# Four pairs of column groups by seven products, with two sums made by adding GpSimd transfers

## The diff under test

There are four folds per feed-forward stage instead of three, so three groups (0, 1 and 6) stay plain instead of five, and a stage has 45 units instead of 42. `RIGHT_SUM` and `FOUR_SUM` are no longer VectorE instructions: GpSimd issues a transfer from HBM that adds the right quarter into the tile of the upper one (the same quarter is also still loaded to its own tile), and a transfer from tile LEFT that adds into tile LOWER. The hand-written orders of the load queue, ScalarE, VectorE and TensorE are rewritten to fit.

```diff
-FU = 42
-FOLDS = 3
-FOLD_GROUPS = ((3, 4), (6, 7), (9, 10))
-
-FOLD_AT = ((7, 8, 10, 11, 12, 13, 14), (19, 20, 22, 23, 24, 25, 26), (31, 32, 34, 35, 36, 37, 38))
-PLAIN_GROUPS = (0, 1, 2, 5, 8)
+FU = 45
+FOLDS = 4
+FOLD_GROUPS = ((2, 3), (4, 5), (7, 8), (9, 10))
+
+FOLD_AT = ((4, 5, 6, 7, 8, 9, 11),
+           (14, 15, 13, 16, 17, 18, 20),
+           (25, 26, 27, 28, 29, 30, 32),
+           (35, 36, 34, 37, 38, 39, 41))
+PLAIN_GROUPS = (0, 1, 6)
...
+SUM_STEP = (1, 16, 1, 16)
...
# SyncE, load queue
                 if u in split_before:
                     sp.wait_ge(lo_ready, split_before[u] + 1)
+                if u in three_before:
+                    sp.wait_ge(fold_made[THREE_SUM], three_before[u] + 1)
...
                     if k:
-                        sp.wait_ge(fold_made[FOUR_SUM], fold_index(f, k))
+                        sp.wait_ge(fold_made[FOUR_SUM], 16 * fold_index(f, k))
                     load_quarter(LEFT, quarter(wg, 0, 256 * FOLD_GROUPS[k][0]))
...
# GpSimd
+            def add_right(f, k):
+
+                _, _, wu, _, _ = ffns[f]
+                pool.wait_ge(fold_landed[UPPER], 16 * (fold_index(f, k) + 1))
+                pool.wait_ge(fold_made[UPPER_SUM], fold_index(f, k) + 1)
+                pool.dma_start(quarters(UPPER), quarter(wu, 1, 256 * FOLD_GROUPS[k][0]), accum_op=ALU.add)\
+                    .then_inc(fold_made[RIGHT_SUM], 16)
+
+            def add_to_lower(f, k):
+
+                pool.wait_ge(fold_landed[LOWER], 16 * (fold_index(f, k) + 1))
+                pool.wait_ge(fold_made[THREE_SUM], fold_index(f, k) + 1)
+                pool.wait_ge(lo_ready, ffns[f][0] + FOLD_AT[k][1] + 1)
+                pool.dma_start(quarters(LOWER), quarters(LEFT), accum_op=ALU.add)\
+                    .then_inc(fold_made[FOUR_SUM], 16)
+
+            def fold_sums(f):
+                for k in range(FOLDS):
+                    add_right(f, k)
+                    add_to_lower(f, k)
...
-                pool.wait_ge(unit_used, ffns[2 + 2 * l][0] + UP_AT[8] + 1)
+                fold_sums(2 + 2 * l)
+                pool.wait_ge(unit_used, ffns[2 + 2 * l][0] + FOLD_AT[FOLDS - 1][5] + 1)
...
# VectorE
-                def right_sum(k):
-
-                    landed(k, RIGHT)
-                    dve.wait_ge(fold_made[UPPER_SUM], fold_index(f, k) + 1)
-                    dve.tensor_tensor(fold_raw[UPPER][:, :], fold_raw[UPPER][:, :], fold_raw[RIGHT][:, :], ALU.add)\
-                       .then_inc(fold_made[RIGHT_SUM], 1)
-
...
-                def four_sum(k):
-
-                    landed(k, LOWER)
-                    dve.wait_ge(fold_made[THREE_SUM], fold_index(f, k) + 1)
-                    dve.wait_ge(lo_ready, u0 + FOLD_AT[k][1] + 1)
-                    dve.tensor_tensor(fold_raw[LOWER][:, :], fold_raw[LEFT][:, :], fold_raw[LOWER][:, :], ALU.add)\
-                       .then_inc(fold_made[FOUR_SUM], 1)
...
# TensorE, order of a stage after its first group
                 gate(1)
                 up(1)
-                pe.wait_ge(prep_ready.sem, prep_ready.at(("rstd rows", f)))
-                down(0)
-                gate(2)
-                up(2)
                 first_product(0)
                 second_product(0)
-                down(1)
                 fifth_product(0)
                 sixth_product(0)
                 third_product(0)
                 seventh_product(0)
+                pe.wait_ge(prep_ready.sem, prep_ready.at(("rstd rows", f)))
+                down(0)
                 fourth_product(0)
-                down(2)
+                down(1)
                 turn_fold(0)
-                up(5)
-                gate(5)
-                down(3)
+                fifth_product(1)
                 first_product(1)
                 second_product(1)
-                down(4)
-                fifth_product(1)
                 sixth_product(1)
                 third_product(1)
                 seventh_product(1)
+                down(2)
                 fourth_product(1)
-                down(5)
+                down(3)
                 turn_fold(1)
-                up(8)
-                gate(8)
-                down(6)
+                up(6)
+                gate(6)
+                down(4)
                 first_product(2)
                 second_product(2)
-                down(7)
                 fifth_product(2)
                 sixth_product(2)
                 third_product(2)
                 seventh_product(2)
+                down(5)
                 fourth_product(2)
+                down(6)
+                turn_fold(2)
+                fifth_product(3)
+                first_product(3)
+                second_product(3)
+                sixth_product(3)
+                third_product(3)
+                seventh_product(3)
+                down(7)
+                fourth_product(3)
                 down_half(8, 0)
-                turn_fold(2)
+                turn_fold(3)
                 down_half(8, 1)
```

More of the change, by code:

```diff
@@ L35 @@
 AHEAD = RING - 1
-FU = 42
-FOLDS = 3
-FOLD_GROUPS = ((3, 4), (6, 7), (9, 10))
-FOLD_AT = ((7, 8, 10, 11, 12, 13, 14), (19, 20, 22, 23, 24, 25, 26), (31, 32, 34, 35, 36, 37, 38))
-PLAIN_GROUPS = (0, 1, 2, 5, 8)
+FU = 45
[6 more added lines that the diff above has]
+PLAIN_GROUPS = (0, 1, 6)
 PLAIN = {g: i for i, g in enumerate(PLAIN_GROUPS)}
 NP = len(PLAIN_GROUPS)
[L46 to L54, removed]
+GATE_AT = {0: 0, 1: 2, 6: 23}
+UP_AT = {0: 1, 1: 3, 6: 22}
+DOWN_AT = {0: 10, 1: 12, 2: 19, 3: 21, 4: 24, 5: 31, 6: 33, 7: 40, 8: 42, 9: 43, 10: 44}
+AFTER_FOLD = {6: 1}
+BEFORE_FOLD = {0: 1, 2: 6}
+SLOT_FREED = {g: g - 2 for g in range(2, NG)}
 FOLD_NAMES = {f"fold {k}": k for k in range(FOLDS)}
-SLOT_BEFORE = {0: None, 1: None, 2: 0, 5: 'fold 0', 8: 'fold 1'}
-FOLD_BEFORE = ((2, 1), ('fold 0', 5), (8, 'fold 1'))
+SLOT_BEFORE = {0: None, 1: None, 6: 'fold 1'}
+FOLD_BEFORE = ((0, 1), ('fold 0', 'fold 0'), (6, 'fold 1'), ('fold 2', 'fold 2'))
 LEFT, UPPER, LOWER, RIGHT = range(4)
 UPPER_SUM, RIGHT_SUM, THREE_SUM, FOUR_SUM = range(4)
+SUM_STEP = (1, 16, 1, 16)
 FOLD_TILE = {0: LEFT, 1: LOWER, 3: LEFT, 4: RIGHT, 5: UPPER, 6: LOWER}
@@ L452, in build @@
         in_ring = []
+        three_before, sum_units = {}, {}
         def plan_rings():
@@ L469, in plan_rings @@
                     split_before[u] = in_ring[r - RING]
+                    if in_ring[r - RING] in sum_units:
+                        three_before[u] = sum_units[in_ring[r - RING]]
+                if place == 2:
+                    sum_units[u] = len(sum_units)
                 in_ring.append(u)
@@ L775, in load_right @@
                     if k:
-                        sp.wait_ge(fold_made[RIGHT_SUM], fold_index(f, k))
                         sp.wait_ge(fold_made[THREE_SUM], fold_index(f, k))
@@ L787, in _ @@
                 load_gate(1)
+                load_left(0)
+                load_upper(0)
                 load_up(1)
[L789 to L792, removed]
                 load_lower(0)
-                load_upper(0)
                 load_right(0)
                 load_down(1)
[L797 to L801, removed]
+                load_down(0)
                 load_left(1)
                 load_upper(1)
-                load_down(4)
+                load_right(1)
                 load_lower(1)
-                load_down(5)
-                load_up(8)
-                load_gate(8)
+                load_down(2)
+                load_down(3)
+                load_up(6)
                 load_right(2)
                 load_upper(2)
-                load_down(6)
+                load_gate(6)
+                load_down(4)
                 load_left(2)
                 load_lower(2)
+                load_down(6)
+                load_down(5)
+                load_left(3)
+                load_upper(3)
+                load_right(3)
+                load_lower(3)
                 load_down(7)
@@ L927, in norm_halves, with quarters @@
                     power([(c + t, c + t + 1, D)], ("norm", j, t), head_squares)
+            def quarters(tile):
+                return fold_raw[tile][:, :].rearrange("p (c n) -> p c n", c=4)
+            def add_right(f, k):
[14 more added lines that the diff above has]
+                    add_to_lower(f, k)
             norm(0)
@@ L947, in _ @@
                 norm(3 + 4 * l)
+                fold_sums(l)
                 norm_halves(4 + 4 * l)
@@ L986, in _ @@
                 norm(11 + 3 * l)
+                fold_sums(3 + 2 * l)
             c = norm_column(15)
@@ L1211, in sum_rounded @@
                 def sum_rounded(k, place):
-                    act.wait_ge(fold_made[FOLD_SUM[place]], fold_index(f, k) + 1)
+                    act.wait_ge(fold_made[FOLD_SUM[place]], SUM_STEP[FOLD_SUM[place]] * (fold_index(f, k) + 1))
                     rounded(u0 + FOLD_AT[k][place])
@@ L1257, in ffn @@
                 up_cross_out(0)
+                quarter_rounded(0, 0)
+                gate_cross_out(1)
```

(205 more changed lines are left out.)

## The computation

```python
# first block: gate and up side by side in one matrix
h = rms_norm(x, g_ffn_pre[i])
gu = h @ w_gate_up[i]                                   # (256, 1024) @ (1024, 5632)
f = (jax.nn.silu(gu[..., :D_FF]) * gu[..., D_FF:]) @ w_down[i]

# second block
def swiglu(x, wg, wu, wd):                              # wg, wu (1024, 2816), wd (2816, 1024)
    return (jax.nn.silu(x @ wg) * (x @ wu)) @ wd
```

## Baseline

| | before |
|---|---|
| runs (us) | 1568.26, 1568.18, 1566.9; median 1568.18 |
| profiled execution: own time, span (us) | 1566.42, 1564.6 |
| PE busy | 1543.8 us (99%) |
| VectorE (DVE) busy | 1330.9 us (85%) |
| ScalarE (ACT) busy | 989.4 us (63%) |
| GpSimd (POOL) busy | 93.4 us (6%) |
| chain that ended last | PE 93%, DVE 4%, ACT 2%, issue 1% |
| granted TensorE clock | 0.999 |
| DMA | 270.84 MB; hardware queue of SyncE 48.8% of 16 engines, GpSimd's queue 1.7% |
| a 1 MB load of `raw`, issue to landing (median) | 5.0 to 5.5 us |
| a 1 MB load of `fold_raw` | 7.4 to 9.1 us |
| 430 to 460 us (inside a feed-forward stage) | PE busy 30.00, DVE 29.02, ACT 22.08 of 30.00 us |

### One profiled run, no edit

The page is one execution under the profiler, slowest core; times in us unless marked ns, Lnnn a source line. Parts: engine busy times, 40 slices in busy tenths (PEclk is TensorE's granted clock), DMA queues, the critical chain, the costliest instruction groups (busy, mean ns, idle before and its releaser), DMA issues.

```text
span 1564.6 us, 21205 instructions
## 1 busy us (share of the span) xinstructions
PE 1543.8 (99%) x8276; PEld 1278.9 (82%) x8276; DVE 1330.9 (85%) x1438; ACT 989.4 (63%) x1382; POOL 93.4 (6%) x184
## 2 busy tenths in 40 slices
PE   9999999999999999999999999999999999999998
PEld 7778888877888888888877888888888887788886
DVE  6869999787999989999658599998999766789997
ACT  7756666675666666666558466665655656666565
POOL 1000000040000000020030000000002003000000
PEclk9999999999999999999999999999999999999999
DMA  8326663624765356575440365637458352074551
GB/s 296 132 81 242 242 215 100 199 81 134 255 222 185 132 177 239 190 255 168 169 135 2 112 241 213 228 119 258 156 207 261 121 186 82 2 254 156 211 214 54
DMA packets 150771, 270.84 MB, mean 173 GB/s; under 512 B 4968, under 2 KB 73824, under 8 KB 150672
## 3 DMA queue, kind: packets, MB, share of 16 engines
q1 hardware_dynamic: 147696, 261.87, 48.8%
q0 software_dynamic: 2544, 7.09, 1.7%
q10 hardware_dynamic: 432, 0.53, 0.1%
HBM read 268.42 MB, written 1.05 MB: 172 GB/s over the span
## 4 chain that ended last, share of the span: by engine, by line
PE 93%; DVE 4%; ACT 2%; issue 1%; DMA 0%; POOL 0%; SPq 0%; POOLq 0%; DVEq 0%; ACTq 0%
PE pair L2778 13%; PE bank L2654 8%; PE bank L2655 8%; PE bank L2656 8%; PE pair L2867 7%; PE pair L2868 7%; PE pair L2871 7%; PE pair L2782 7%; PE bank L2748 6%; PE bank L2721 3%; PE pair L3135 2%; PE bank L3186 1%; PE bank L3156 1%; PE pair L2654 1%; PE pair L2922 1%; PE pair L2655 1%
## 5 line engine op out<-in xcount | busy, mean ns | idle before, releaser
L1646 DVE TENSOR_TENSOR w_lo<-raw,w_hi 128x2048 fp32r<-128x2048 f32 (+2 forms) x185 | 419.3, 2275 | 58.5 <-ACT w_hi L1013 57.3
L1013 ACT ACTIVATE w_hi<-raw 128x2048 fp32r<-128x2048 f32 (+2 forms) x189 | 358.7, 1904 | 100.8 <-PE bank L2656 46.8
L1013 ACT ACTIVATE w_hi<-fold_raw 128x2048 fp32r<-128x2048 f32 x108 | 206.9, 1916 | 72.8 <-PE pair L2782 32.9
L1646 DVE TENSOR_TENSOR w_lo<-fold_raw,w_hi 128x2048 fp32r<-128x2048 f32 x108 | 245.7, 2283 | 1.6 <-ACT w_hi L1013 1.1
L2778 PE MATMUL pair<-xt,w_hi 128*128 128x512 f32 x912 | 221.7, 394 | 0.1
L2654 PE MATMUL bank<-w_hi,hid_hi 128*128 128x512 f32 x528 | 206.5, 391 | 0.0
L2655 PE MATMUL bank<-w_hi,hid_lo 128*128 128x512 f32 x528 | 205.7, 390 | 0.0
L2656 PE MATMUL bank<-w_lo,hid_hi 128*128 128x512 f32 x528 | 205.6, 389 | 0.0
L2778 PEld LDWEIGHTS pair<-xt,w_hi 128*128 128x128 f32 x912 | 167.7, 188 | 33.3 <-issue 0.5
L2782 PEld LDWEIGHTS pair<-xt,w_lo 128*128 128x128 f32 x912 | 118.1, 191 | 5.2
L2782 PE MATMUL pair<-xt,w_lo 128*128 128x256 f32 x912 | 119.7, 283 | 0.0
(11 more groups left out here) (355 smaller groups left out, 2572.3 us busy)
## 6 DMA issues: line engine op xcount, KB each, us to landing
raw<-in_ffn_wd SPq DMA_DIRECT2D x44, 1024.0 KB, 5.2
fold_raw<-in_w_gate_up SPq DMA_DIRECT2D x24, 1024.0 KB, 9.1
fold_raw<-in_ffn_wg SPq DMA_DIRECT2D x24, 1024.0 KB, 9.1
fold_raw<-in_ffn_wu SPq DMA_DIRECT2D x24, 1024.0 KB, 7.4
raw<-in_w_down SPq DMA_DIRECT2D x22, 1024.0 KB, 5.0
raw<-in_w_in SPq DMA_DIRECT2D x21, 1024.0 KB, 5.2
raw<-in_w_gate_up SPq DMA_DIRECT2D x20, 1024.0 KB, 5.1
raw<-in_ffn_wg SPq DMA_DIRECT2D x20, 1024.0 KB, 5.4
```

Source lines behind the costliest of these rows:

```text
L1013: act.activation(w_hi[u % RING][:, 0:filled(u)], raw_of(u)[:, 0:filled(u)], ACT.Copy)\
L1646: dve.tensor_tensor(w_lo[s][:, 0:filled(u)], raw_of(u)[:, 0:filled(u)], w_hi[s][:, 0:filled(u)].bitcast(F32), ALU.subtract)\
```

## Timing with the edit

The kernel now needs 1.9% more time.

The changed kernel takes 1597.71 us (median of 4 runs, 1596.76 to 1598.48) against 1568.16 us: ratio 1.019, 95% interval 1.0172 to 1.0208, so 29.5 us slower.

What follows compares the result with a forecast made beforehand. The prediction took TensorE's executed work to bound the feed-forward stages, with VectorE staying ahead. From 1568.2 us it took 11.6 us saved by the folds and added 5 us of lost TensorE time: about 1561 us, range 1554 to 1588 us.

Steps and rivals of the forecast that it cites:

- TensorE paces the feed-forward stages: Feed-forward stages: TensorE never stops, so time there is what it executes, as long as nearly full VectorE stays ahead.
- A fold saves 1.9 us a stage, 11.6 us in all: Each of six feed-forward stages: four plain units, 22.2 us, become seven products and a turning, 20.3 us; all on the path.
- I expect a microsecond of lost TensorE time per stage from that, 5 us in all.: Feed-forward stages: VectorE's work less evenly spread, first fold directly on the second group, folds paired closely; 5 us lost in all.
- some 87% of TensorE's: VectorE's summed work per feed-forward stage, claimed to stay about where it was: three more splits, but fewer sums.
- The way to the other side: Folds 1 and 3: adding transfers taking 15 us or more lose 5 us and more per stage; slower overall given 0.32.
- the 12 us that were reckoned to be free: Folds 1 and 3: some 12 us between the issue of the last sum and its product, for the adding transfer.
- VectorE's instruction price: VectorE in feed-forward stages: each sum takes 2.28 us, and two go for each pair of groups that was folded.

## Review

### Why the prediction was wrong

The measured time, 1597.7 us, lies above the range of 1554 to 1588 us, and on the other side of the forecast of 1561 us.

**The main cause.** With the first fold put directly behind the second group, VectorE has more to do ahead of the end of that fold than TensorE's work hides, and TensorE comes to the last turning of a stage 4.4 to 5.1 us later than before, 28.6 us over the six stages. Two runs show it. With only VectorE's order at the opening changed, the kernel took 1598.8 us. With four of VectorE's splits there also cut to an eighth of their columns, 7.2 us less work for it in a stage, the kernel took 1566.5 us, and fold 0 was turned 5.5 us sooner. The early row sums are a second cause that hides behind the same loss: by themselves, in the kernel before, they cost 5.0 us a stage (1594.8 us). The two don't add up, since either of them keeps TensorE back until about the same moment. The narrowed splits were not run with the row sums left early, so how much of the loss stays then is open.

**TensorE paces the feed-forward stages.** True before, where the trace shows no wait of TensorE in the stage from 401 to 553 us. It failed for the opening of the changed kernel. The prediction made it a condition ("as long as VectorE stays ahead") and then checked it with a sum over the whole stage.

**A fold saves 1.9 us a stage, 11.6 us in all.** Right within 0.2 us a stage. Unrounded, the prediction's own prices give 1.97 us, 11.8 us in all. The unit prices came out the same (3.65 + 1.91 us, 0.93 us, 0.87 us). In the kernel with the changed order, the four narrowed splits, and the low part of the second turned group made one split earlier, the waits for the opening and for that low part are off. It took 1558.3 us, 9.8 us less than before, and reached the last turning 1.7 us earlier on average.

**"I expect a microsecond of lost TensorE time per stage from that, 5 us in all."** This is the step that failed. The place was named rightly, row sums, column sums and splits pressed together behind the second group, but the size was off. The 29.5 us that the change cost together with the 11.6 us that it should have saved make 41.1 us lost, 6.9 us per stage, instead of 5 us in all. Some 5.4 us a stage of it is the opening (32.2 us came back with the narrowed splits), 1.4 us is the second product of fold 1, which waited for the low part of the second turned group behind a sum and a split (8.2 us came back when it was moved ahead of the split).

The reason given for the small term was a busy share of "some 87% of TensorE's" per stage, and no stage shows that. Over the whole program VectorE is busy for 1330.9 us against TensorE's 1543.8 us, 86%, but inside the six stages it is 95% (144.75 of 152.00 us in the one from 401 to 553 us), and in the first 50 us of that one 49.93 of 50.00 us. What little it has to spare lies in the later two thirds, and a surplus behind fold 1 can't pay a debt ahead of it.

**How the wait shows.** In the changed kernel it shows as one gap of 3.3 us ahead of the second gate unit, followed by a stretch at half clock, and it looks like one badly placed instruction. Moving that instruction ahead changed nothing, 1598.8 us: the gap turned into four waits of 0.7 to 1.6 us, and the turning of fold 0 came at the same time. In both orders TensorE began the first down unit 0.1 us behind VectorE's split of it, 37 us after VectorE had made the row factors. In the kernel before, the same early row sums alone made the same gap and cost 26.7 us (1594.8 us). So the order was enough to lose the time in the old kernel, and the one other order that was tried was not enough to win it in the new one. How the loss would fall with row sums made by another engine was not tried.

**The way to the other side: late adding transfers, about 1590 us.** The sign came true and the mechanism did not. They landed in 7.5 and 10.7 us, under the 12 us that were reckoned to be free, and cut to an eighth of their bytes they left the time at 1597.9 us. They help: with the two sums back on VectorE, and no adding transfers, the kernel took 1680.3 us. The prediction named one strong way to the slow side and put the other, the backlog, down as a small term of the sum.

**VectorE's instruction price.** 2.28 us each, by the rows; start to start in the timeline it is 2.20 us. In the Trainium skill, "VectorE: DVE Perf Modes", section "The TRN2 errata", an fp32 `tensor_tensor` add of N elements takes (N + 151) / 0.96 ns, 2291 ns for 2048; the trace agrees for adds and subtracts (means of 2280 to 2288 ns in the kernel before). The price was not in doubt, only how many of them stand in a row.

### What to carry to other kernels

When work is moved between stages, add up the helper engine's work from the point where its inputs exist to each deadline of the main engine, not over the stage: here 13 instructions of 2.2 us, and shorter ones between them, stood ahead of the first down unit. Take the busy shares from the stage, and from its stretches, that the change touches: 86% over this program was 95% in the stage and over 99% in its opening. An engine that is full need not be the one that is waited for, as the kernel before shows (49.93 of 50.00 us, and no wait). And a gap behind a full engine can be one of order, which another order removes, or of amount, which it only moves; take work off the engine to see which. A gap with a clear releaser is not yet a cause, until taking it away has moved the end.

### What the runs showed of the hardware

- Adding GpSimd transfers of 1 MB landed in 7.5 us (SBUF to SBUF) and 10.7 to 11.0 us (from HBM), against 5 to 7.7 us for plain loads in the same kernel, and took GpSimd 0.88 and 1.31 us each to issue. VectorE's splits of 2048 columns beside them had means of 2286 and 2287 ns, against 2283 and 2288 ns before. The software queue's share went from 1.7% to 18.4% of the 16 engines, for 57.42 MB instead of 7.09.
- A TensorE gap of 3.3 us was followed by a fall of the granted clock (0.83 over 410 to 420 us; 16 matmuls took 5.53 instead of 3.82 us). With waits of 0.7 to 1.6 us spread over the same stretch it stayed at 1.00. The Trainium skill, "TensorE: Matmul & The Clock Gate", section "HAM oscillation — how this bites in real kernels", describes such a fall where the bursts of matmuls are parted by waits for transfers, and the next burst starts cold; the trace agrees, for a wait for VectorE. In the changed kernel the fall cost nothing that can be measured: without it the kernel took 1598.8 us, with it 1597.7 us, since TensorE was about to wait for VectorE anyway. In the kernel before with early row sums, where VectorE was not behind, it was paid in full: 16 matmuls took 5.41 us, 1.6 us more than usual, and all later work of the stage came 5.0 us later, the gap of 3.3 us and this.
